# Moving filler cells between the waits of a gated-delta head

### What is the reference?

```python
def _gdn_branch(qa, ka, va, za, ga, ba, p, s0):
    qkv = silu(_centred_dwconv(concat([qa, ka, va]), p['gdn_conv']))
    q, k, v = split(qkv)
    q, k = _l2norm(_heads(q)), _l2norm(_heads(k))     # x * rsqrt(sum(x * x) + EPS)
    ...
    o_f, s_f = _gdn_chunked(q, k, v, g[0], beta[0], s0[:, 0])
    o_b, s_b = _gdn_chunked(flipped q, k, v, g[1], beta[1], s0[:, 1])
    o = _rmsnorm(o_f + _flip(o_b), p['gdn_norm'])
    return _unheads(o) * silu(za), (s_f, s_b)

def _gdn_chunked(q, k, v, g, beta, s0):
    a = where(strict, (k * beta) @ k.T * decay, 0)
    t = inverse(a + eye)                              # triangular
    u, w = t @ (v * beta), t @ (k * beta * exp(g))
    qk = (q @ k.T) * decay
    def step(s, ...):                                 # one chunk after the other
        v_new = u - w @ s
        o = (q * exp(g)) @ s + qk @ v_new
        s = s * exp(g_last) + k_dec.T @ v_new
        return s, o
```

### Which lines change?

Two cells are moved from behind K by Q to the place ahead of q's sum. In the recurrence the second cell of steps 1 and 2 is left out, and so is the call at the end of the last step, which found no cell left before. The two cells that are left over then run in `ahead.finish()`, ahead of o's sum. All 64 cells of a head still run.

```diff
                     ahead = Ahead(B, int(l * STREAM_HALVES + h * 8 + (STREAM["gates"] + 8)), 4)
-                    ahead.cells(16)
+                    ahead.cells(18)
                     B.wait("act", "q squared")
                     B.did(column_sums(wa, wt(9)), "q sum")
...
                     B.did(each_tile(wb, wt(1), wt(0)), "qk")
-                    ahead.cells(9)
+                    ahead.cells(7)
...
                                 B.did(mm(out[:, 0:P], T(INV_T[d], t), T(REST[d], t), start=True, stop=True), f"vnew{d}{n}")
-                            ahead.cells(1)
+                            if n > 2:
+                                ahead.cells(1)
                         for d in range(2):
...
-                        ahead.cells(1)
+                        if n < TILES - 1:
+                            ahead.cells(1)
                     ahead.finish()
```

### Where does the old version spend its time?

One profiled execution on the slowest core, in us unless ns is written; L12 is line 12 of the kernel. 1 busy time (PEld: TensorE's weight loads), 2 busy tenths in 40 slices (PEclk: granted clock), 3 DMA queues, 4 the chain that ended last, 5 costly groups with the idle time before them and its releaser, 6 DMA issues. The chain is left out here.

```text
span 3222.8 us, 61131 instructions
## 1 busy us (share of the span) xinstructions
PE 2983.1 (93%) x25410; PEld 2757.1 (86%) x25410; DVE 1628.5 (51%) x3102; ACT 775.9 (24%) x1490; POOL 2070.9 (64%) x2491
## 2 busy tenths in 40 slices
PE   6899898999999989999978998989999989999996
PEld 1499888899998888889968898889999988787996
DVE  1256766633334954458956766673333475444112
ACT  1332342211111123220024342232111112233000
POOL 3184654477886774548866654455888777553886
PEclk9999999999999999999989999999999999999998
DMA  8521121123343541136641221112333343111323
GB/s 326 204 84 44 60 66 52 45 79 85 85 112 123 189 133 47 40 115 215 210 174 53 72 67 50 45 61 66 86 86 86 91 162 120 53 40 51 104 73 115
DMA packets 103590, 319.69 MB, mean 99 GB/s; under 512 B 16208, under 2 KB 25552, under 8 KB 102160
## 3 DMA queue, kind: packets, MB, share of 16 engines
q1 hardware_dynamic: 72576, 263.38, 25.7%
q10 hardware_dynamic: 30736, 52.40, 4.8%
HBM read 302.65 MB, written 13.08 MB: 98 GB/s over the span
## 5 line engine op out<-in xcount | busy, mean ns | idle before, releaser
L518 POOL TENSOR_SCALAR w_hi<-raw 128x256 fp32r<-128x256 f32 x1216 | 1064.9, 901 | 1084.7 <-PE projection L612 524.2
L525 POOL TENSOR_TENSOR w_lo<-raw,w_hi 128x256 fp32r<-128x256 f32 x1232 | 956.0, 807 | 6.3 <-ACT w_hi L1129 6.3
L610 PE MATMUL projection<-h_hi,w_hi 128*128 128x320 f32 x2304 | 741.8, 322 | 6.4 <-ACTq L1350 2.0
L611 PE MATMUL projection<-h_lo,w_hi 128*128 128x320 f32 x2304 | 712.7, 309 | 0.9 <-issue 0.9
L612 PE MATMUL projection<-h_hi,w_lo 128*128 128x320 f32 x2304 | 713.1, 310 | 0.1
L565 PE MATMUL projection<-h_hi,w_hi 128*128 128x320 f32 x1984 | 624.7, 315 | 37.0 <-POOLq L530 27.6
L566 PE MATMUL projection<-h_lo,w_hi 128*128 128x320 f32 x1984 | 619.5, 312 | 0.0
L567 PE MATMUL projection<-h_hi,w_lo 128*128 128x320 f32 x1984 | 619.2, 312 | 0.0
L610 PEld LDWEIGHTS projection<-h_hi,w_hi 128*128 128x128 f32 x2304 | 435.2, 189 | 13.7 <-issue 10.3
L611 PEld LDWEIGHTS projection<-h_lo,w_hi 128*128 128x128 f32 x2304 | 435.6, 189 | 1.1 <-issue 1.1
L612 PEld LDWEIGHTS projection<-h_hi,w_lo 128*128 128x128 f32 x2304 | 434.5, 189 | 0.5 <-issue 0.5
(11 more groups left out here) (405 smaller groups left out, 4280.7 us busy)
## 6 DMA issues: line engine op xcount, KB each, us to landing
raw<-in_w_stream SPq DMA_DIRECT2D x308, 512.0 KB, 3.6
wide<-in_w_wide SPq DMA_DIRECT2D x128, 512.0 KB, 3.5
work<-in_w_ada SPq DMA_DIRECT2D x64, 512.0 KB, 5.0
work<-rows ACTq DMA_DIRECT2D x32, 320.0 KB, 3.8
xo<-rows ACTq DMA_DIRECT2D x32, 320.0 KB, 4.4
xo<-in_x ACTq DMA_DIRECT2D x1, 5120.0 KB, 16.2
work<-in_x ACTq DMA_DIRECT2D x16, 320.0 KB, 5.4
x_kept<-xo ACTq DMA_DIRECT2D x4, 1280.0 KB, 5.1
```

What stands on the lines that cost most here:

```text
L518: nc.gpsimd.tensor_scalar(w_hi[:, s, cs, :], raw[:, s, cs, :], 1.0, None, ALU.mult).then_inc(split_part, 1)
L525: nc.gpsimd.tensor_tensor(w_lo[:, s, cs, :], raw[:, s, cs, :], w_hi[:, s, cs, :].bitcast(F32), ALU.subtract).then_inc(split_part, 1)
L610: mm(o, w_hi[:, half, c, :], h_hi[:, k, hs], start=(k == 0), stop=False)
L611: mm(o, w_hi[:, half, c, :], h_lo[:, k, hs], start=False, stop=False)
```

### How long did it take before?

| | |
|---|---|
| time, median of 3 (range) | 3224.18 us (3224.14 to 3224.85) |
| profiled execution, its own time / its span | 3224.6 us / 3222.8 us |
| mean granted clock of TensorE | 0.977 |
| busy: TensorE / VectorE / ScalarE / GpSimd | 2983.1 (93%) / 1628.5 (51%) / 775.9 (24%) / 2070.9 us (64%) |
| matmuls of the cells (lines 610 to 612) | 2304 each; in a run of cells their starts lie 0.15 us apart, so 0.88 us a cell |

### What did the forecast say?

Time was taken to change only where TensorE idles because VectorE and ScalarE are late. About 0 from q's sum and levels, some 3 us lost at o's sum, perhaps 1 to 2 us gained by clock: 3226 us, between 3215 and 3238.

### Did it help?

Run time went up by 0.86%.

| | before | after |
|---|---|---|
| time, median (range, runs) | 3224.16 us (3218.53 to 3224.85, 4) | 3251.03 us (3245.98 to 3254.71, 4) |
| ratio to before | | 1.0086, 95% interval 1.0068 to 1.0104 |
| span of the profiled execution | 3222.8 us | 3250.2 us |
| busy: TensorE / VectorE / GpSimd | 2983.1 / 1628.5 / 2070.9 us | 2990.1 / 1646.7 / 2085.0 us |

The change makes the kernel 27 us slower. VectorE executes the same instructions as before and is busy 18.2 us longer. Here are TensorE's waits after the change (line that waited, releaser, us in total, times, longest). Two lines were added to the file, so VectorE's line 1754 is now 1756.

The account below looks back on a forecast made before the run.

Parts of the forecast that it names:

- the two ends cancel: about 0: Q's sum against first level masks: TensorE arrives 1.76 us earlier, then waits that much longer for VectorE; net about 0.
- Two cells more fill 1.76 us: Ahead of q's sum: TensorE waits 2.4 us a head, 19.4 us in eight heads; two more cells fill 1.76 us each.
- O's sum: Ahead of o's sum: ScalarE's copy and square end later, so the sum comes 1.3 us later, 0.4 net, some 3 us over eight heads.
- net of the recurrence: In the recurrence: o starts about 0.45 us earlier without its filler cell; two steps a head give back about 0.9 us.
- The clock: Granted clock: longer idle before levels may cost some 2 us a head (3240 us); shorter q's-sum wait may save 1 to 2.

### Why was the prediction wrong?

It gave 3226 us, 3215 to 3238, no change as the likeliest; the kernel took 3251 us, 0.86% more.

**The main cause.** Two cells more ahead of q's sum let TensorE use up the third half of weights earlier, which releases GpSimd's split of the fifth half about 4 us earlier, counted from q's sum. Its subtraction of the low part then runs beside VectorE operations whose inputs lie in SBUF, and these take up to 1.32 us instead of 0.82. VectorE sets the time of the first level product, so the stretch from the turning of v to that product grew from 13.3 us in most heads to 14.5 to 14.8, 10.2 us in eight heads. TensorE then waited 3.7 to 4.0 us ahead of the levels, the granted clock in the level stretch was 0.92 to 0.96 in all eight heads, and that stretch grew by another 5.0 us. The number that shows the cause: with the change as it is and only that subtraction held back until VectorE was past those operations, the kernel took 3227.7 us instead of 3251.0; with that subtraction left out, 3226.1 us; with the same hold in the kernel before, nothing changed (0.9993 of it).

The Trainium skill says so on the page "SBUF — State Buffer", section "Who interferes with whom": a VectorE instruction with two inputs in SBUF contends with a GpSimd instruction that reads SBUF. This case's trace agrees: operations of 128x640 with two SBUF inputs that started while a subtraction ran took up to 1.32 us instead of 0.82, and those with one input in PSUM stayed at 0.82 to 0.83 us beside it.

Both runs also put the low part of the sixth half behind the first level product, where it no longer meets the last level mask. And both give back more than the 15 us that the two stretches lost by the change, as they go below what was before the change: the hold by 1.3 us in the stretch to the first level product and 4.3 us in the levels, leaving the subtraction out by 6.3 us in the first of the two. The rest of the 26.3 us that the heads lost is 11.6 us up to q's sum, 3.7 us won back from there to the turning of v, and 3.2 us ahead of o's sum. That the lower clock made the level stretch longer is not shown: in the second head it took 40.82 us at 0.96 and 40.74 at 1.00, and with only the cells of the recurrence moved the eight stretches together fell by 4.1 us at unchanged clocks.

**The step that failed: "the two ends cancel: about 0".** What two cells fill ahead of q's sum was to come back as a longer wait ahead of the levels, 8 x 1.76 = 14.1 us; that wait grew by 24.4 us. The prediction saw rightly that VectorE's chain, and not TensorE, sets the time of the first level product. It took that chain as fixed. But the chain's length depends on when GpSimd works, and GpSimd works when TensorE has used up a half. Moving a cell moves a split.

**"Two cells more fill 1.76 us" of the wait ahead of q's sum** failed too. The wait of 2.4 us a head was a mean: before, it was 0.7 us in the first head of each layer, 1.2 in one other and 3.35 in five, so the two cells could have filled 11.4 us in all, not the 13 that the prediction names. And the 17th cell needs a half that GpSimd had not yet split. TensorE waited up to 2.2 us for it, 18.3 us in all with a few other cells, and q's sum came 0.7 to 1.7 us later in the later heads of a layer and 2.3 us later after the first cell in the first ones. With the low part of that half left out, so that it came in time, the kernel was still at 3244.9 us: some 6 to 7 us of 27, and the intervals of the two kernels overlap.

**O's sum** was right: it was put at 0.4 us a head later, net of the recurrence, about 3 us in all, and the stretch from the first vnew product to o's sum was 25.1 instead of 24.7 us in every head, 3.2 us. The steps came out as well: in the second head the last o was whole 1.0 us sooner after the first vnew product (0.9 was forecast), and the copy stood ahead of the square. But that was not all of this half of the change. Alone it took 3230.6 us, 8.6 us more than the kernel before in runs beside it: in most heads the next q's sum came 0.35 us later still, the wait ahead of it grew from 3.35 to 3.70 us, and the granted clock in the 4.5 us behind that wait was 0.50 to 0.62 in all six heads that follow another, where it had been 1.00 in three. From q's sum to the turning of v these heads lost 7.2 us. The prediction had no term for what a later o's sum does to the next head.

**The clock** was named as a cost in the level stretch (some 2 us a head, 3240 us in all) and as a gain of 1 to 2 us at q's sum. Behind q's sum the heads got 3.7 us back; in the second head the granted clock was 1.00 where 0.62 had stood. In the level stretch it was low in all eight heads, as feared, but the stretch grew by 5.0 us and not by 16, and no run parts the clock from the rest of that.

### What carries over to other kernels?

Filler on the busiest engine is not neutral: it uses up buffers, and using them up sets off the next producer. Before moving it, find which transfer or conversion each filler releases, and what that will then run beside. Before a wait is filled, see whether the data of the filler is there by then: a buffer that is just in time for 16 cells is late for the 17th. And take no chain of another engine as fixed when a third engine shares its memory: compare the duration of the same operation, line by line, in the two traces.

### What did the runs show of the hardware that was not expected?

A VectorE operation on 128x5 elements took 0.59 us instead of 0.17 beside GpSimd's subtraction, as much added (0.42) as the large ones (0.33 to 0.50). The single subtractions of the fifth half in the second head, after the change, show why (start, duration):

```profile
364.49 1.32 POOL L525 TENSOR_TENSOR w_lo<-raw,w_hi 128x256 fp32r<-128x256 f32 x1
365.77 1.31 POOL L525 TENSOR_TENSOR w_lo<-raw,w_hi 128x256 fp32r<-128x256 f32 x1
367.06 0.73 POOL L525 TENSOR_TENSOR w_lo<-raw,w_hi 128x256 fp32r<-128x256 f32 x1
367.76 0.73 POOL L525 TENSOR_TENSOR w_lo<-raw,w_hi 128x256 fp32r<-128x256 f32 x1
```

VectorE's small operations of 0.59 us, begun at 366.52 and 367.22, ended 0.02 to 0.03 us after the subtraction that was running; its large ones of 1.23 and 1.32 us, begun at 365.26 and 367.85, ended 0.68 us after it. So what is added here is the rest of the running subtraction, not a share of VectorE's work. The first of the small ones reads a single tensor, and it waited too. The first subtraction began 0.09 us behind a VectorE operation, which kept its 0.82 us, and took 1.32 us itself instead of 0.73. In these rows whoever came second paid. That fits the time of four subtractions: 2.81 us in the sixth half of the kernel before, with VectorE mostly on PSUM, and 3.95 to 3.99 us beside these operations.

TensorE's clock after a wait can't be read from the length of that wait alone: with the fifth half's subtraction left out, two heads waited 1.71 us ahead of the levels, and the granted clock of the level stretch was 0.96 in one and 1.00 in the other.
